# Attention steps taken in twos across chunk borders, one bias point behind the dense work, a third local query buffer, and inputs cut into slabs

## The chip, the cores and the metric

The kernel runs on one Trainium2 chip with all 8 cores. Each core computes one of the 8 sequences of the batch, with the same weights; the cores exchange nothing. The metric is the device time in microseconds of the slowest core, and the figure quoted is the median of the runs.

A core has TensorE (PE in the profile; its weight loads are listed as PEld), VectorE (DVE), ScalarE (ACT), GpSimd (POOL) and SyncE (SP). Here POOL and SP also issue all DMA transfers: POOL those that cast float32 to bfloat16 on the way, SP the plain ones.

## What is computed

One encoder layer on x of 2048 tokens by 1024 channels per core. Cut to what matters:

```python
h = x @ w_in                       # q, k, v and gate path of mixers A and B, two merge gates
ya = windowed_sink_attention(qa, ka, va, sink_a)   # 8 heads, |t-s| <= 128, ALiBi, sink logit
ya = (ya * silu(za)) @ w_proj_a
qh = axial_rope(rms_norm_heads(qb, qnorm_b)); kh = axial_rope(rms_norm_heads(kb, knorm_b))
yb = blockwise_global_attention(qh, kh, vb)        # 8 heads, all 2048 keys
yb = (yb * silu(zb)) @ w_proj_b
y = (sigmoid(ga + b_a) * ya + sigmoid(gb + b_b) * yb) @ w_out
out = layer_norm(2 ** 0.25 * x + y, ln_g, ln_b)
```

## The kernel before

The program is written as one ordered list of operations. `Sched` derives the semaphore waits from the tiles that each operation names, and every engine then runs its own operations strictly in the order of that list. So what matters is the order in which `build_program` names them.

**Stages.** A first stage (to about 85 us) loads the x slices and the first weights (`load_ws`, `load_xt`), computes q and k of mixer B with norm and rotation, all keys and all values. Then come four attention windows, one for each chunk of 512 queries, and a closing stage of dense work for the last chunk. The eight `switch` memsets on DVE (L293) mark where a buffer changes its use; three of them stand at the starts of windows 1, 2 and 3.

**Items and steps.** An item is one pair of heads of one mixer for one chunk: ("B", c, Q) has 16 steps, one for each block of 128 keys; ("A", c, Q) has 3 steps, each for 512 score columns near the diagonal. A window has 4 B items and 4 A items, 76 steps. Window 0 runs B B B A A B A A, window 1 B A B A B A A B, windows 2 and 3 A B A B A B A B. A step is: `scores` (two matmuls of 64 rows, side by side, into a pair of PSUM banks; there are two pairs, used in turn), `exp` (one ACT operation over both banks into a PT slot), for A steps `bias` (a DVE multiply of the PT slot by the exponentiated distance table BIASC), `pv` (four matmuls of 32 columns side by side into bank XBK) and `ones` (the row sums into bank YBK).

**The loop.** `batches` groups the steps: two B steps, or one A step. One turn of the loop over `all_b` (44 a window) issues: the scores and exps of the batches ahead, so that at least two steps are started; the `pv` of this batch; `ones` once four steps are owed or the item ends; at an item's end `epilogue` (DVE multiplies XBK by the gate path into O); the `bias` multiplies of the next one or two batches; `turn` (DVE transposes the sums out of YBK, 4 jobs are queued for the rest); a share of dense work (`pump`); and `tick`, which issues at most one queued DVE job and one background weight load. `quiet` holds the jobs back while an A batch is among the next two.

**Dense work.** `fill` is a queue of groups of matmuls into the banks 6 and 7, each 128x128 matmul cut into four 32-column ones while `tiled` is set. Here four such matmuls are called a quad. A group is 8 quads (`QA` queries of mixer A, `Z` gate paths, `GT` merge gates, `WO` output projection) or 4 (`PJ` branch projections). A closing operation drains each group: `QA` a DVE copy (L480); `Z` an ACT tanh and then a DVE multiply; `GT` an ACT tanh; `PJ` a DVE multiply, every second one with an add; `WO` a DVE multiply-add and a bn_stats, then the layer norm's jobs. The quads left in a window are shared evenly over the batches left in it. `window_fill(w)` queues the local queries of the next chunk (`add_qas(w + 1)`), the gates and projections of chunk w-1 (`p3_all`), the gate paths of the next chunk and the output projection. Before window 0 the queue holds the local queries of chunks 0 and 1 and the gate paths of both.

**Buffers.** QA, the local queries, has two buffers of 4 KB a partition, PT has 6 slots of 2 KB. After their last use the buffers of QB and QA take x tiles for the residual (`XB`, `xslot`, `xrg`). WROT holds two weight groups of four 256 KB pieces; `seq` lists the order in which groups are loaded, `load_wg` loads a piece when the last use of its predecessor is issued.

Of the kernel before, what the change touches and what calls it, by code (L numbers as in the profile page):

```python
# [170 lines left out]
def build_program():  # L171
    nc = bass.Bass("TRN2", target_bir_lowering=False)
    d_xT = nc.dram_tensor("xT", [4, 128, 4096], F32, kind="ExternalInput").ap()
    d_x = nc.dram_tensor("x", [SEQ, DM], F32, kind="ExternalInput").ap()
    d_ws = nc.dram_tensor("ws", [128, 8192], F32, kind="ExternalInput").ap()
    d_wg = nc.dram_tensor("wg", [7, 128, 4096], F32, kind="ExternalInput").ap()
    d_wpa = nc.dram_tensor("wpa", [128, 4096], F32, kind="ExternalInput").ap()
    d_wpb = nc.dram_tensor("wpb", [128, 4096], F32, kind="ExternalInput").ap()
    d_wo = nc.dram_tensor("wo", [128, 8192], F32, kind="ExternalInput").ap()
    d_cvec = nc.dram_tensor("cvec", [128, 20], F32, kind="ExternalInput").ap()  # L180
# [8 lines left out]
    with contextlib.ExitStack() as es:  # L189
        def sb(name, shape, dt):  # L190
            return es.enter_context(nc.sbuf_tensor(name, shape, dt))
# [8 lines left out]
        WR = sb("WR", [128, 8192], F32)  # L200
        PT = sb("PT", [128, 6, 2, 512], BF16)
        G = sb("G", [128, 5, 512], F32)
# [31 lines left out]
        QAF = QA[:].rearrange("p n c t -> p n (c t)").bitcast(F32)  # L234
        XB += [QBF[:, i, :] for i in range(3)] + [QAF[:, i, :] for i in range(2)]
        WPA = WR[:, 0:2048].bitcast(BF16).rearrange("p (c o) -> p c o", c=4)
# [8 lines left out]
        RG_SZ, RG_W, RG_T = ("RG", "SZ"), ("RG", "W"), ("RG", "T")  # L245
        RG_Q0, RG_Q1 = ("RG", "Q0"), ("RG", "Q1")
        RG_B = [("RG", "B", n) for n in range(4)]
        RG_B0, RG_B1, RG_B2 = RG_B[0:3]
        RG_Q = [RG_Q0, RG_Q1]

# [44 lines left out]
        def load_ws(kc, after=()):  # L295
            dma("pool", WS[:, kc, :], d_ws[:, kc * 1024:(kc + 1) * 1024], [RG_SZ] + list(after), [("WS", kc)])

        def load_xt(n, k0, k1, after=()):
            dma("pool", XT[:, n, k0:k1, :], d_xT[n, :, k0 * 512:k1 * 512].rearrange("p (k t) -> p k t", t=512),
                list(after), [("XT", n, k) for k in range(k0, k1)])  # L300

        def wg_piece(g, slot, f):
            dma("pool", WROT[:, slot, f, :, :],
                d_wg[g, :, f * 1024:(f + 1) * 1024].rearrange("p (k c) -> p k c", c=128), [], [("W", slot, f)])

# [172 lines left out]
        def add_qa(gi, c, n, last=True):  # L478
            def fin(bank):
                s.op("dve", lambda e: e.tensor_copy(out=QA[:, n % 2, c, :], in_=PS[:, bank, :]),  # L480
                     reads=pk(bank) + [RG_Q[n % 2]], writes=[("QA", c, n % 2)])
            fill.append((("QA", c, n), q_wrot(gi, c, n, last), fin))

# [76 lines left out]
        def xrg(t):  # L560
            return {2: RG_B0, 3: RG_B1, 4: RG_B2, 5: RG_Q0, 6: RG_Q1}.get(xslot(t), RG_T)

# [109 lines left out]
        def load_wp():  # L672
            for w_, d_, k_, n in ((WPA, d_wpa, "WPA", 4), (WPB, d_wpb, "WPB", 4), (WO, d_wo, "WO", 8)):
                for q in range(n):
                    slow.append((lambda w_, d_, k_, q: lambda: dma(
                        "pool", w_[:, q, :], d_[:, q * 1024:(q + 1) * 1024], [RG_W], [(k_, q)]))(w_, d_, k_, q))

# [7 lines left out]

        seq = [0, 1, 2] + [0, 3, 4, 5, 6, 1, 2] * 2 + [3, 4, 5, 6] * 2
        seq_n = [0]
# [67 lines left out]
        class Step:  # L755
            def __init__(self, it, kind, c, Q, idx, last):
                self.it, self.kind, self.c, self.Q, self.idx, self.last = it, kind, c, Q, idx, last
                k = st_n[0]
                st_n[0] += 1
                self.pair = 2 * (k % 2)  # L760
                self.slot = k % 6
                if kind == "B":
                    self.parts = [(idx, 0, 512)]
                else:
                    b = 4 * Q
                    ps = [[(b - 1, 0, 128), (b + 2, 128, 512)], [(b, 0, 256), (b + 3, 256, 512)],
                          [(b + 1, 0, 384), (b + 4, 384, 512)]][idx]
                    self.parts = [p_ for p_ in ps if 0 <= p_[0] < 16]
                self.lo, self.hi = self.parts[0][1], self.parts[-1][2]

            def scores(self):
                Q, c = self.Q, self.c
                for j, a, b in self.parts:
                    for h in range(2):
                        rows = slice(64 * h, 64 * h + 64)
                        js = slice(j * 128, (j + 1) * 128)
                        if self.kind == "B":
                            lh, rh = KB[rows, js], QB[rows, Q, c, a:b]
                            rd = [("KB", j), RG_B[Q]] + [("QB", t) for t in range(4 * Q, 4 * Q + 4)]
# [129 lines left out]
        def window_fill(w):  # L909
# [196 lines left out]
```

How the kernel before makes its waits and increments, by code:

```python
        def run_stream(e, engobj):  # L116
            waited = {}
            def wait(semkey, sem, val):
                if waited.get(semkey, 0) >= val:
                    return
                waited[semkey] = val
                engobj.wait_ge(sem, val)
            for o in streams[e]:
                for d in o.deps:
                    p = ops[d]
                    if p.dma:
                        wait(("d",) + p.dsem, dsems[p.dsem[0]][p.dsem[1]], p.dval)
                    elif self._need_sync(p, o):
                        wait(("e", p.eng), esem[p.eng], p.cnt)
                if o.dma:
                    sem = dsems[o.dsem[0]][o.dsem[1]]
                    if o.dval > 16:
                        wait(("d",) + o.dsem, sem, o.dval - 16)
                    o.fn(engobj).then_inc(sem, 16)
                else:
                    ins = o.fn(engobj)
                    if o.signal:
                        ins.then_inc(esem[e], 1)
            if e in DMA_POOL:
                last = {}
                for o in streams[e]:
                    if o.dma:
                        last[o.dsem] = o.dval
                for k, v in last.items():
                    wait(("d",) + k, dsems[k[0]][k[1]], v)
```

## Time and profile before

| what | value |
|---|---|
| median of 3 runs | 631.74 us (631.27 to 701.59) |
| the profiled execution | 632.53 us |
| its span on the slowest core (core 4) | 630.8 us; the 8 cores lie between 624.4 and 630.8 us |
| granted TensorE clock, mean over the span | 0.986 to 0.990 on all cores |
| busy share of the span | PE 91%, ACT 62%, DVE 60%, PEld 42%, POOL 20% |
| chain that ended last | PE 80%, issue 5%, DVE 5%, ACT 4%, DMA 4% |
| DMA | 58.14 MB, mean 92 GB/s |

The page describes one execution, on the slowest core. Its first part gives the busy time of each engine, its second cuts the span into 40 equal slices and gives the busy share in tenths. The trace behind it answers for single stretches, engines and tiles. The span and the device time differ by 1.7 us, which lie around the first and the last instruction.

### The profile page before, as it was taken

The page shows a single profiled execution, that of the slowest core. Times are in us where ns is not written, and L with a number is a line of the kernel's source. Part 1 is how long each engine was busy: PE and PEld are TensorE (multiplying, and loading weights), DVE is VectorE, ACT ScalarE, POOL GpSimd, SP SyncE. Part 2 cuts the span into 40 slices and gives each one's busy share as a digit, 9 for nine tenths or more (in the row PEclk, how much of TensorE's full clock was granted, in tenths as well). Part 3 has the DMA queues.
Part 4 walks back from the last instruction along what each step waited for, and adds up shares of the span by engine and source line. Part 5 has one row for each costly group of instructions (what it writes and reads, how often), then busy time and mean ns, then how long its engine had stood idle before and what let it go on. Part 6 is the DMA issues. An engine that isn't in the chain of part 4 may idle for free.

```text
span 630.8 us, 21781 instructions; the slowest of 8 cores (624.4 to 630.8 us)
## 1 busy us (share of the span) xinstructions
PE 577.2 (91%) x8451; PEld 263.4 (42%) x8464; DVE 375.7 (60%) x766; ACT 389.9 (62%) x515; POOL 124.2 (20%) x193
## 2 busy tenths in 40 slices
PE   2789988999999899999999999999999999999990
PEld 1256643334443434444444444444444444444440
DVE  3088871334665454447865776467577555697367
ACT  0055668888986767766857576767767787612210
POOL 3267643022011101111121111111111101021022
PEclk9889999999999999999999999999999999999996
DMA  8976906677246444343478247636962443169003
GB/s 132 167 113 104 148 16 129 107 103 119 66 61 110 59 65 66 43 66 52 58 113 171 35 86 131 107 52 123 171 163 36 104 67 53 19 171 161 3 15 120
DMA packets 26806, 58.14 MB, mean 92 GB/s; under 512 B 3024, under 2 KB 5200, under 8 KB 26448
## 3 DMA queue, kind: packets, MB, share of 16 engines
q0 software_dynamic: 21520, 39.36, 44.7%
q1 hardware_dynamic: 5184, 17.38, 8.1%
q8 instruction: 69, 1.13, 0.8%
q14 instruction: 33, 0.27, 0.2%
HBM read 86.65 MB, written 8.39 MB: 151 GB/s over the span
## 4 chain that ended last, share of the span: by engine, by line
PE 80%; issue 5%; DVE 5%; ACT 4%; DMA 4%; POOL 1%; DVEq 0%; ACTq 0%; POOLq 0%
PE PS L257 79%; ACT PT L276 3%; DMA SZ<-ws 3%; DVE QB L282 1%; DMA XT<-xT 1%; PE PS L421 1%; ACT G L276 1%; DVE STT L586 1%; DVE G L282 1%; DVE WR L279 0%; DVE QA L282 0%; POOL T L279 0%; POOL SM L279 0%; DVE TR L830 0%; ACT WR L276 0%
## 5 line engine op out<-in xcount | busy, mean ns | idle before, releaser
L276 ACT ACTIVATE PT<-PS 128x1024 bf16<-128x1024 f32 (+1 forms) x304 | 293.6, 1018 | 85.5 <-PE PS L257 84.7
L257 PE MATMUL PS<-XT,WROT 128*32 128x512 bf16 (+1 forms) x3174 | 220.2, 379 | 5.8 <-DVE G L282 3.7
L257 PEld LDWEIGHTS PS<-XT,WROT 128*32 128x32 bf16 (+1 forms) x3176 | 96.0, 97 | 88.7 <-issue 10.0
L286 POOL DMA_DIRECT2D WROT<-wg x100 | 53.5, 536 | 325.2 <-PE PS L257 317.2
L257 PE MATMUL PS<-PT,VX 128*32 128x512 bf16 (+3 forms) x1376 | 97.7, 358 | 1.2 <-ACT WR L276 0.7
L257 PE MATMUL PS<-QB,KB 64*128 64x512 bf16 x512 | 81.0, 381 | 7.1 <-ACT PT L276 6.4
L276 ACT ACTIVATE G<-PS,CVH 128x512 f32<-128x512 f32 x64 | 44.1, 689 | 60.4 <-PE PS L257 60.4
L282 DVE SCALAR_TENSOR_TENSOR G<-G,PS 128x512 f32<-128x512 f32 x64 | 43.0, 681 | 64.1 <-PE PS L257 62.3
L257 PE MATMUL PS<-SZ,XT 128*128 128x384 bf16 (+1 forms) x249 | 57.3, 374 | 16.0 <-DMA XT<-xT 15.7
L257 PE MATMUL PS<-SZ,WR 128*32 128x512 bf16 (+1 forms) x830 | 64.4, 379 | 2.6 <-ACT G L276 2.0
L257 PE MATMUL PS<-WR,T 128*32 128x512 bf16 (+1 forms) x734 | 60.7, 379 | 0.8 <-DVE SZ L282 0.5
L257 PE MATMUL PS<-PT,ONES 128*32 128x256 bf16 (+1 forms) x1216 | 47.3, 272 | 1.5 <-issue 1.5
L282 DVE SCALAR_TENSOR_TENSOR SZ<-G,PS 128x512 bf16<-128x512 f32 x32 | 21.9, 685 | 44.6 <-ACT G L276 22.8
L257 PEld LDWEIGHTS PS<-PT,VX 128*32 128x32 bf16 x1376 | 22.2, 94 | 59.1 <-issue 56.7
L257 PEld LDWEIGHTS PS<-QB,KB 64*128 64x128 bf16 x512 | 18.2, 93 | 66.4 <-issue 64.5
L279 DVE TENSOR_TENSOR O<-PS,SZ 128x512 f32<-128x512 f32 x32 | 22.0, 688 | 35.1 <-PE PS L257 34.9
L257 PEld LDWEIGHTS PS<-SZ,XT 128*128 128x128 bf16 x256 | 24.9, 102 | 38.9 <-issue 23.0
L257 PEld LDWEIGHTS PS<-PT,ONES 128*32 128x32 bf16 x1216 | 32.2, 97 | 16.9 <-issue 1.7
L257 PEld LDWEIGHTS PS<-SZ,WR 128*32 128x32 bf16 (+1 forms) x832 | 26.8, 97 | 28.0 <-issue 5.0
L279 POOL TENSOR_TENSOR WR<-WR 128x320 f32<-128x320 f32 x32 | 33.0, 1054 | 25.9 <-DVE WR L279 25.9
L257 PEld LDWEIGHTS PS<-WR,T 128*32 128x32 bf16 (+1 forms) x736 | 26.6, 97 | 27.0 <-issue 1.5
L279 POOL TENSOR_TENSOR SM<-SM,NHALF 128x1 f32<-128x1 f32 x16 | 12.3, 767 | 122.4 <-DVE SM L595 115.1
(68 smaller groups left out, 455.5 us busy)
## 6 DMA issues: line engine op xcount, KB each, us to landing
WROT<-wg POOLq DMA_DIRECT2D x100, 256.0 KB, 5.1
T<-x SPq DMA_DIRECT2D x8, 512.0 KB, 6.5
out<-T SPq DMA_DIRECT2D x8, 512.0 KB, 3.6
QB<-x SPq DMA_DIRECT2D x6, 512.0 KB, 5.7
out<-QB SPq DMA_DIRECT2D x6, 512.0 KB, 4.5
SZ<-ws POOLq DMA_DIRECT2D x8, 256.0 KB, 8.1
XT<-xT POOLq DMA_DIRECT2D x2, 1024.0 KB, 10.5
WR<-wo POOLq DMA_DIRECT2D x8, 256.0 KB, 7.0
```

Of the source, the lines that this page charges most:

```text
L257: s.op("pe", lambda e: e.matmul(out, lhsT=lhsT, rhs=rhs, start=start, stop=stop, skip_group_check=skip), reads=reads, writes=writes)
L276: s.op("act", lambda e: e.activation(out=out, in_=in_, func=func, **kw), reads=reads, writes=writes)
L279: s.op(eng, lambda e: e.tensor_tensor(out=out, in0=in0, in1=in1, op=op), reads=reads, writes=writes)
L282: s.op("dve", lambda e: e.scalar_tensor_tensor(out=out, in0=in0, scalar=scalar, in1=in1, op0=op0, op1=op1), reads=reads, writes=writes)
L286: s.op(eng, lambda e: e.dma_start(out=out, in_=in_), reads=reads, writes=writes, dma=True)
L421: s.op("pe", (lambda o_, i_: lambda e: e.transpose(o_, i_, IDENT[:]))(o_, i_), reads=[("QO", i), ("IDENT",), RG_W], writes=pk(bk))
L586: s.op("dve", lambda e: e.bn_stats(out=STT[:, st, 6 * h:6 * h + 6], in_=xh), reads=[("XB", i, h), rg], writes=[("STT", st, h)])
```

## The change

Six edits.

1. `batches` takes two steps at a time whatever their kind and across item borders, so a batch can be the last step of one item and the first of the next (76 steps, 38 batches a window).
2. The loop starts exactly the next batch, then finishes this one step by step (`finish`: `pv`, `ones`, `epilogue` where the item ends). If the first of the two steps ends its item, the dense share goes between the two steps' `pv`. The `bias` multiplies of the next batch come once, behind the dense share, and only for that batch.
3. `quiet` is set for the middle of the dense share only, if the next batch has an A step; the job of `tick` is always issued.
4. QA has a third buffer, PT falls from 6 slots to 4. The queries of chunk 2 are computed before window 0's other dense work is through, those of chunk 3 in window 1, none in window 2; one weight group less is loaded.
5. The x tile of t = 15 is loaded at the start of window 3 and not after it.
6. The host lays xT, ws, wg, wpa, wpb and wo out as slabs of [128, 1024] float32 that are contiguous in HBM, where a 4 KB row of a piece had followed the last one at a pitch of 16 KB (xT, wg, wpa, wpb) or 32 KB (ws, wo). Bytes and destinations are the same.

```diff
-    d_xT = nc.dram_tensor("xT", [4, 128, 4096], F32, kind="ExternalInput").ap()
+    d_xT = nc.dram_tensor("xT", [4, 4, 128, 1024], F32, kind="ExternalInput").ap()
-    d_ws = nc.dram_tensor("ws", [128, 8192], F32, kind="ExternalInput").ap()
-    d_wg = nc.dram_tensor("wg", [7, 128, 4096], F32, kind="ExternalInput").ap()
+    d_ws = nc.dram_tensor("ws", [8, 128, 1024], F32, kind="ExternalInput").ap()
+    d_wg = nc.dram_tensor("wg", [7, 4, 128, 1024], F32, kind="ExternalInput").ap()
...
-        PT = sb("PT", [128, 6, 2, 512], BF16)
+        PT = sb("PT", [128, 4, 2, 512], BF16)
-        QA = sb("QA", [128, 2, 4, 512], BF16)
+        QA = sb("QA", [128, 3, 4, 512], BF16)
...
-            dma("pool", XT[:, n, k0:k1, :], d_xT[n, :, k0 * 512:k1 * 512].rearrange("p (k t) -> p k t", t=512),
+            dma("pool", XT[:, n, k0:k1, :].rearrange("p (j k) t -> p j (k t)", k=2),
+                d_xT[n, k0 // 2:k1 // 2].rearrange("j p c -> p j c"),
                 list(after), [("XT", n, k) for k in range(k0, k1)])
...
-        seq = [0, 1, 2] + [0, 3, 4, 5, 6, 1, 2] * 2 + [3, 4, 5, 6] * 2
+        seq = [0, 1, 2] + [0, 3, 4, 5, 6, 1, 2] + [3, 4, 5, 6, 1, 2] + [3, 4, 5, 6] * 2
...
         for c in range(4):
-            add_qa(g_qa, c, 1)
+            add_qa(g_qa, c, 1, False)
+        for c in range(4):
+            add_qa(g_qa, c, 2)
...
         def batches(steps):
             out, i = [], 0
             while i < len(steps):
-                n = 1 if steps[i].kind == "A" else 2
-                out.append(steps[i:i + n])
-                i += n
+                out.append(steps[i:i + 2])
+                i += 2
             return out
...
             if w == 3:
-                switch(RG_Q0)
-                for t in range(9, 12):
+                switch(RG_Q[1])
+                switch(RG_Q[2])
+                for t in (9, 10, 11, 15):
                     background((lambda t: lambda: load_x(t))(t))
-            if w < 3:
-                add_qas(w + 1)
+            if w == 1:
+                add_qas(3)
...
+        def finish(st):
+            st.pv()
+            st.ones()
+            return epilogue(st.kind, st.c, st.Q) if st.last else None
+
+        def dense_part(n):
+            pump(n // 2)
+            step_jobs()
+            pump(n - n // 2)
+
         for i, (w, bt) in enumerate(all_b):
             if i < len(closing):
                 closing[i]()
-            while started < len(all_b) and sum(len(b_) for _, b_ in all_b[i + 1:started]) < 2:
-                start_batch(all_b[started][1])
-                started += 1
-            for st in bt:
-                st.pv()
-            owed.extend(bt)
-            if len(owed) == 4 or bt[-1].last:
-                for st in owed:
-                    st.ones()
-                owed.clear()
-            if bt[-1].last:
-                turn = epilogue(bt[-1].kind, bt[-1].c, bt[-1].Q)
-            for k in (i + 1, i + 2):
-                if k < len(all_b) and k not in biased and (k == i + 1 or not all_b[i + 1][1][-1].last):
-                    biased.add(k)
-                    for st in all_b[k][1]:
-                        st.bias()
-            if bt[-1].last:
-                turn()
+            after = all_b[i + 1][1] if i + 1 < len(all_b) else []
+            start_batch(after)
+            quiet[0] = any(st.kind == "A" for st in after)
             rem = sum(len(f[1]) for f in fill) + (len(cur[0][1]) - cur[0][4] if cur[0] is not None else 0)
-            share = rem * weights[i] / left_b[w] + carry
+            share = rem / left_b[w] + carry
             n_mm = int(share)
             carry = share - n_mm
-            left_b[w] -= weights[i]
-            pump(n_mm // 2)
-            step_jobs()
-            pump(n_mm - n_mm // 2)
-            quiet[0] = any(k < len(all_b) and all_b[k][1][0].kind == "A" for k in (i + 1, i + 2))
+            left_b[w] -= 1
+            if bt[0].last:
+                turn = finish(bt[0])
+                turn()
+                dense_part(n_mm)
+                for st in bt[1:]:
+                    finish(st)
+            else:
+                turn = [finish(st) for st in bt][-1]
+                if turn:
+                    turn()
+                dense_part(n_mm)
+            for st in after:
+                st.bias()
+            quiet[0] = False
             tick()
...
-        switch(RG_Q1)
-        load_x(15)
```

## Rows read from the trace of the kernel before

**Rows 1.** Waits of TensorE over the span: us in total, times, longest.

```profile
PE PS L257 <- DMA XT<-xT: 15.7, 4, 11.1
PE PS L257 <- ACT PT L276: 7.2, 17, 1.1
PE PS L257 <- DVE G L282: 4.3, 4, 1.7
```

**Rows 2.** Busy us (x instructions) of each engine by stage, clock, DMA share, GB/s.

```profile
86.00:191.00 105.00, 96.44 (x1589) 41.95 (x1591) 47.53 (x101) 87.71 (x108) 19.44 (x33) 1.00 0.53 90
191.00:317.30 126.30, 120.61 (x2128) 53.07 (x2124) 71.91 (x158) 87.59 (x100) 16.46 (x30) 1.00 0.46 65
317.30:443.50 126.20, 126.20 (x2246) 56.56 (x2238) 83.44 (x170) 87.20 (x101) 17.59 (x32) 1.00 0.58 102
443.50:551.00 107.50, 104.00 (x1802) 46.67 (x1790) 65.66 (x144) 79.08 (x89) 11.12 (x19) 1.00 0.47 88
551.00:631.00 80.00, 62.51 (x290) 28.01 (x288) 56.05 (x101) 14.30 (x19) 14.51 (x17) 0.93 0.39 93
```

**Rows 3.** Timeline of TensorE in window 1, a turn of two B steps.

```profile
263.00 0.62 PE L257 MATMUL PS<-PT,VX 128*32 128x512 bf16 x8
263.44 0.61 PE L257 MATMUL PS<-PT,ONES 128*32 128x256 bf16 x16
263.87 1.69 PE L257 MATMUL PS<-XT,WROT 128*32 128x512 bf16 x28
265.49 0.61 PE L257 MATMUL PS<-QB,KB 64*128 64x512 bf16 x4
```

**Rows 4.** Timeline of TensorE in window 1, a turn of one A step.

```profile
282.85 0.39 PE L257 MATMUL PS<-QA,KA 64*128 64x256 bf16 x4
283.17 0.40 PE L257 MATMUL PS<-PT,VX 128*32 128x384 bf16 x8
283.40 0.50 PE L257 MATMUL PS<-PT,ONES 128*32 128x256 bf16 x12
283.72 1.69 PE L257 MATMUL PS<-XT,WROT 128*32 128x512 bf16 x28
285.34 0.39 PE L257 MATMUL PS<-QA,KA 64*128 64x384 bf16 x4
```

**Rows 5.** Timeline of ScalarE, then TensorE, in window 0, two turns of B steps.

```profile
165.90 3.88 ACT L276 ACTIVATE PT<-PS 128x1024 bf16<-128x1024 f32 x4 [0.20 <-PE PS L257]
169.90 0.60 ACT L276 ACTIVATE G<-PS 128x512 f32<-128x512 f32 x1
170.69 3.88 ACT L276 ACTIVATE PT<-PS 128x1024 bf16<-128x1024 f32 x4 [0.19 <-PE PS L257]
...
165.36 0.61 PE L257 MATMUL PS<-QB,KB 64*128 64x512 bf16 x4
...
170.15 0.60 PE L257 MATMUL PS<-QB,KB 64*128 64x512 bf16 x4
```

**Rows 6.** Timeline of TensorE in window 0, first and last of four A turns.

```profile
151.37 0.39 PE L257 MATMUL PS<-QA,KA 64*128 64x384 bf16 x4
...
157.64 0.60 PE L257 MATMUL PS<-QB,KB 64*128 64x512 bf16 x4
```

**Rows 7.** Timeline in window 1 where a bias multiply held DVE back.

```profile
278.69 0.69 DVE L279 TENSOR_TENSOR PT<-PT,BIASC 128x1024 bf16<-128x1024 bf16 x1 [1.14 <-ACT PT L276]
279.31 1.28 DVE L282 SCALAR_TENSOR_TENSOR G<-G,PS 128x512 f32<-128x512 f32 x2
...
280.13 0.40 PE L257 MATMUL PS<-XT,WROT 128*32 128x512 bf16 x4 [1.15 <-DVE G L282]
```

**Rows 8.** Groups of instructions by form: busy us, mean ns | idle before.

```profile
L282 DVE SCALAR_TENSOR_TENSOR G<-G,PS 128x512 f32<-128x512 f32 x64 | 43.0, 681 | 64.1 <-PE PS L257 62.3 <-ACT PT L276 1.7
L279 DVE TENSOR_TENSOR PT<-PT,BIASC 128x1024 bf16<-128x1024 bf16 x40 | 27.0, 687 | 6.5 <-ACT PT L276 6.3
L279 DVE TENSOR_TENSOR O<-PS,SZ 128x512 f32<-128x512 f32 x32 | 22.0, 688 | 35.1 <-PE PS L257 34.9
L282 DVE SCALAR_TENSOR_TENSOR SZ<-G,PS 128x512 bf16<-128x512 f32 x32 | 21.9, 685 | 44.6 <-ACT G L276 22.8 <-PE PS L257 21.4
L276 ACT ACTIVATE G<-PS 128x512 f32<-128x512 f32 x32 | 19.2, 599 | 11.1 <-PE PS L257 10.6
L830 DVE STREAM_TRANSPOSE TR<-PS 128x256 f32<-128x256 f32 x32 | 14.1, 440 | 0.0
```

**Rows 9.** DMA queues from 52 to 66 us: packets, MB, share of 16 engines.

```profile
q0 software_dynamic: 857, 1.58, 76.9%
```

**Rows 10.** The same from 151 to 163 us, in which LNG and LNB land.

```profile
q0 software_dynamic: 576, 1.57, 62.4%
```

**Rows 11.** The same from 98 to 112 us, with two x tiles on SP's queue.

```profile
q1 hardware_dynamic: 288, 1.05, 20.7%
```

**Rows 12.** Timeline of SP's queue at the start of window 2.

```profile
334.02 3.28 SPq L286 DMA_DIRECT2D T<-x  x2
```

**Rows 13.** DMA issues: KB each, us to landing.

```profile
T<-x SPq DMA_DIRECT2D x8, 512.0 KB, 6.5
```

More of the change, by code:

```diff
@@ L234, in build_program @@
         QAF = QA[:].rearrange("p n c t -> p n (c t)").bitcast(F32)
-        XB += [QBF[:, i, :] for i in range(3)] + [QAF[:, i, :] for i in range(2)]
+        XB += [QBF[:, i, :] for i in range(3)] + [QAF[:, i, :] for i in range(1, 3)]
         WPA = WR[:, 0:2048].bitcast(BF16).rearrange("p (c o) -> p c o", c=4)
@@ L245, in build_program @@
         RG_SZ, RG_W, RG_T = ("RG", "SZ"), ("RG", "W"), ("RG", "T")
-        RG_Q0, RG_Q1 = ("RG", "Q0"), ("RG", "Q1")
         RG_B = [("RG", "B", n) for n in range(4)]
         RG_B0, RG_B1, RG_B2 = RG_B[0:3]
-        RG_Q = [RG_Q0, RG_Q1]
+        RG_Q = [("RG", "Q", n) for n in range(3)]
         s = Sched(nc)
@@ L295, in load_ws @@
         def load_ws(kc, after=()):
-            dma("pool", WS[:, kc, :], d_ws[:, kc * 1024:(kc + 1) * 1024], [RG_SZ] + list(after), [("WS", kc)])
+            dma("pool", WS[:, kc, :], d_ws[kc], [RG_SZ] + list(after), [("WS", kc)])
         def load_xt(n, k0, k1, after=()):
-            dma("pool", XT[:, n, k0:k1, :], d_xT[n, :, k0 * 512:k1 * 512].rearrange("p (k t) -> p k t", t=512),
+            dma("pool", XT[:, n, k0:k1, :].rearrange("p (j k) t -> p j (k t)", k=2),
+                d_xT[n, k0 // 2:k1 // 2].rearrange("j p c -> p j c"),
                 list(after), [("XT", n, k) for k in range(k0, k1)])
@@ L303, in wg_piece @@
             dma("pool", WROT[:, slot, f, :, :],
-                d_wg[g, :, f * 1024:(f + 1) * 1024].rearrange("p (k c) -> p k c", c=128), [], [("W", slot, f)])
+                d_wg[g, f].rearrange("p (k c) -> p k c", c=128), [], [("W", slot, f)])
         bg = []
@@ L479, in fin @@
             def fin(bank):
-                s.op("dve", lambda e: e.tensor_copy(out=QA[:, n % 2, c, :], in_=PS[:, bank, :]),
-                     reads=pk(bank) + [RG_Q[n % 2]], writes=[("QA", c, n % 2)])
+                s.op("dve", lambda e: e.tensor_copy(out=QA[:, n % 3, c, :], in_=PS[:, bank, :]),
+                     reads=pk(bank) + [RG_Q[n % 3]], writes=[("QA", c, n % 3)])
             fill.append((("QA", c, n), q_wrot(gi, c, n, last), fin))
@@ L560, in xrg @@
         def xrg(t):
-            return {2: RG_B0, 3: RG_B1, 4: RG_B2, 5: RG_Q0, 6: RG_Q1}.get(xslot(t), RG_T)
+            return {2: RG_B0, 3: RG_B1, 4: RG_B2, 5: RG_Q[1], 6: RG_Q[2]}.get(xslot(t), RG_T)
         x_next = {0: 3, 1: 4, 2: 5, 3: 6, 4: 7, 5: 8, 6: 12, 7: 13, 8: 14}
@@ L675, in load_wp @@
                     slow.append((lambda w_, d_, k_, q: lambda: dma(
-                        "pool", w_[:, q, :], d_[:, q * 1024:(q + 1) * 1024], [RG_W], [(k_, q)]))(w_, d_, k_, q))
+                        "pool", w_[:, q, :], d_[q], [RG_W], [(k_, q)]))(w_, d_, k_, q))
         def s_post(p):
@@ L760, in __init__ @@
                 self.pair = 2 * (k % 2)
-                self.slot = k % 6
+                self.slot = k % 4
                 if kind == "B":
@@ L780, in scores @@
                         else:
-                            lh, rh = KA[rows, js], QA[rows, Q % 2, c, a:b]
-                            rd = [("KA", j), ("QA", c, Q % 2), RG_Q[Q % 2]]
+                            lh, rh = KA[rows, js], QA[rows, Q % 3, c, a:b]
+                            rd = [("KA", j), ("QA", c, Q % 3), RG_Q[Q % 3]]
                         mm(PS[:, self.pair + h, a:b], lh, rh, True, True, rd, pk(self.pair + h))
@@ L880, in build_program @@
         all_b = [(w, bt) for w, its in enumerate(windows) for bt in batches(make(its))]
-        weights = [1.0 for _ in all_b]
-        left_b = [sum(x for x, (w, _) in zip(weights, all_b) if w == k) for k in range(4)]
+        left_b = [sum(w == k for w, _ in all_b) for k in range(4)]
         def start_batch(bt):
@@ L975, in build_program @@
         s_rope(15, sbk[15])
-        started = 1
         carry = 0.0
-        owed = []
-        biased = set()
+        def finish(st):
[6 more added lines that the diff above has]
+            pump(n - n // 2)
         for i, (w, bt) in enumerate(all_b):
@@ L1045, in _pack, with _slabs @@
     return np.ascontiguousarray(m.reshape(128, k * len(cols)))
+def _slabs(m):
+    return np.ascontiguousarray(m.reshape(128, -1, 1024).transpose(1, 0, 2))
 def _const_tables():
@@ L1071 @@
     QA_, KA_, VA_, ZA_, QB_, KB_, VB_, ZB_, GA_, GB_ = 0, 512, 640, 768, 1280, 1792, 1920, 2048, 2560, 3584
-    ws = _pack(w, _pair_idx(QB_) + _cols(KB_, 128) + _cols(VA_, 128) + _cols(VB_, 128) + _cols(KA_, 128))
+    ws = _slabs(_pack(w, _pair_idx(QB_) + _cols(KB_, 128) + _cols(VA_, 128) + _cols(VB_, 128) + _cols(KA_, 128)))
     groups = [_pair_idx(QA_), _pair_idx(ZB_), _pair_idx(ZA_)]
@@ L1075 @@
         groups.append(_cols(GA_ + 256 * g, 256) + _cols(GB_ + 256 * g, 256))
-    wg = np.stack([np.concatenate([_pack(w, g[128 * f:128 * f + 128]) for f in range(4)], axis=1) for g in groups], axis=0)
+    wg = np.stack([np.stack([_pack(w, g[128 * f:128 * f + 128]) for f in range(4)], axis=0) for g in groups], axis=0)
     rows = np.array(_pair_idx(0), dtype=np.int64)
     every = _cols(0, DM)
-    wpa = _pack(np.asarray(w_proj_a, np.float32)[0][rows], every)
-    wpb = _pack(np.asarray(w_proj_b, np.float32)[0][rows], every)
-    wo = _pack(np.asarray(w_out, np.float32)[0], every)
+    wpa = _slabs(_pack(np.asarray(w_proj_a, np.float32)[0][rows], every))
+    wpb = _slabs(_pack(np.asarray(w_proj_b, np.float32)[0][rows], every))
+    wo = _slabs(_pack(np.asarray(w_out, np.float32)[0], every))
     cvec = np.zeros((128, 20), np.float32)
@@ L1100 @@
         m = dict(shared)
-        m["xT"] = np.ascontiguousarray(x[b].T.reshape(8, 128, 4, 512).transpose(2, 1, 0, 3).reshape(4, 128, 4096))
+        m["xT"] = np.ascontiguousarray(x[b].T.reshape(4, 2, 128, 4, 512).transpose(3, 0, 2, 1, 4).reshape(4, 4, 128, 1024))
         m["x"] = np.ascontiguousarray(x[b])
```

6 lines of the change are left out of this document (3 added, 3 removed).

## The prediction

> **What bounds the kernel now.** I read the waits of TensorE first: of what it waited for, 15.7 us is the first x and weight slices landing, 7.2 us is exps and 4.3 us a DVE operation that drains a dense bank [rows 1]. Then busy time by stage [rows 2]. The five rows are windows 0 to 3 and the closing stage. In window 2 TensorE is busy for all 126.2 us. In windows 1 and 3 it is idle for 5.7 and 3.5 us, 9.2 together. In window 0 it is idle for 8.6 of 105 us, with ACT busy for 87.7.
>
> Third, the timeline inside windows. A turn of two B steps with 7 quads runs from 263.00 to 265.49 up to its next scores, and the values follow 0.54 behind the scores [rows 3]. Values, sums and dense quads explain it: 7 quads start at 263.87 and the scores at 265.49, 1.62 us, so a quad is 0.213 us (512 columns) and 0.13 remain; the two steps' scores are 2 x 0.213 and 0.11 remain. A turn of one A step shows the same remainders: scores to values 0.32 = 0.213 + 0.11, dense to the next scores 1.62 for 7 quads [rows 4]. So each turn pays 0.25 us for going from 32-column to 64-row matmuls and back, whatever it holds. A step costs 0.213 scores + 0.213 values + 0.107 sums = 0.533 us. Test on window 2: 76 x 0.533 = 40.5, 44 turns x 0.25 = 11.0, and 352 quads (32 queries, 192 gates and projections, 64 gate paths, 64 output) x 0.213 = 75.0; sum 126.5 against 126.2 measured [rows 2]. Windows 1 to 3 are thus TensorE's count of turns and quads plus stalls.
>
> Window 0 is different: two B turns take 4.79 us (165.36 to 170.15), of which ACT is busy 3.88 + 0.60 and waits 0.2 [rows 5]. TensorE would need 2 x (0.53 + 0.43 + 0.21 + 0.14 + 4 x 0.213) = 4.3. There ACT sets the pace.
>
> **The change part by part**, against the profiled execution (632.53 us, 0.8 above the median; span 630.8 and 1.7 around it).
>
> *Fewer turns.* 38 instead of 44 a window. In windows 1 to 3: 18 x 0.25 = **-4.5 us**.
>
> *Queries of chunk 2 in window 0, of chunk 3 in window 1.* Window 2 loses 32 quads: 32 x 0.213 = **-6.8 us**; window 1 exchanges one set for the other. Window 0 gets the 32: about 5.5 quads a turn. A B turn then needs 0.53 + 0.43 + 0.21 + 0.14 + 5.5 x 0.213 = 2.48 on TensorE where it took 2.40, so 29 undisturbed turns cost +2.6: ACT's time hides most of the added work, and queries drain over DVE. The A turns took 157.64 - 151.37 = 6.27 for four, 1.57 each [rows 6], 12 of them 18.8 us; six pairs x 2.48 = 14.9, so -3.9. Window 0 in sum **-1.3 us**. Without ACT's cover the quads would cost 6.8 there; that end stays in the range.
>
> *Sums at every turn, PT of four slots.* The same quads, in another order; both are 32-column matmuls and no remainder stands between them at 263.44 [rows 3]. An exp writes a slot whose values were issued ahead of its own scores, so no new wait. 0.
>
> *Bias behind the dense work, one side: stalls that go.* Now the bias multiply stands ahead of the drains and waits for its exp; at 278.69 DVE had been idle for 1.14 us on it, two drains followed, and TensorE waited 1.15 us for a bank [rows 7]. Behind the dense work this can't happen. Of the 9.2 us idle in windows 1 and 3 I take 2 to stay: **-7.2 us** (bounds 0 and -9.2).
>
> *The other side: stalls that come.* The values of a batch wait for its bias, which is now last in DVE's queue. In window 1 a turn is 0.53 + 0.43 + 0.21 + 0.14 + 8.4 x 0.213 = 3.1 us. From the start of a batch's scores its exps run from 0.54 to 2.48 (165.36 to 165.90, then 2 x 0.97 [rows 5]), its values are due at 3.1 + 0.53 = 3.63 and 3.95. Case one, no drain late in the share (gates drain over ACT alone, 128 of 320 quads): biases 1.51 to 2.2 and 2.48 to 3.17, no stall. Case two, a gate path ends in the share: its tanh (0.60) stands behind the exps, until 3.1, its multiply (0.69) until 3.8, the biases (2 x 0.69) until 4.5 and 5.2 [rows 8]: values 0.9 late, then 0.35 more, 1.25 us. Case three, projections, 0.68 each and 0.69 for the add: 0 to 1.3 by where they end. 29 batches hold an A step (6, 7, 8, 8 by window). Some 17 (60%) meet a drain, at 0.7 on average: **+12 us**. Bounds: nothing, and 29 x 1.25 = 36. Queued behind the late bias are the job of `tick` and the next item's O multiply; TensorE's scores for the next batch are ahead of it, so ACT goes on.
>
> *Item ends inside a batch.* 13 of them (A items, or B15 with A0) put only the dense share between the O multiply and transpose (0.69 + 0.44) and the next values; today scores lie between too. With 1.2 to 1.8 us of share I take **+1 us** (0 to 13 x 0.7 = 9).
>
> *Slabs.* Only the first stage waits for loads, 15.7 us. The software queue's packets took 0.769 x 16 x 14 / 857 = 0.201 us with weights at a 16 KB pitch [rows 9], and 0.624 x 16 x 12 / 576 = 0.208 in the stretch in which the contiguous LNG and LNB land [rows 10]. No gain shows: 0. The other bound is SP's contiguous x tiles without a cast, 0.207 x 16 x 14 / 288 = 0.161 [rows 11]: 20% of the 24 us of the first loads, -4.8 us. The Trainium skill (DMA: Bandwidth & Descriptors, Latency and other measured facts) speaks against a gain: copies of tiles lose little at a row pitch of 512 KiB (207 GB/s against 214) and much only at megabytes; an estimate from it is 3% of the wait, 0.5 us. This trace has no copy that differs in pitch alone.
>
> *Moved and dropped transfers.* One weight group less (4 x 256 KB); DMA is busy for half of each window, no window's TensorE waits for it. The x tile of t = 15 goes ahead of weight pieces in the background list, one turn later for them, where a piece has two groups, over 30 quads, of time; on SP it waits only for the memset. Its use is in the closing stage, so it moves nothing there. The x tile of t = 3 is requested 334.0 - 317.3 = 17 us into window 2 [rows 12] and lands about 6.5 us later [rows 13], 23; it would be needed at 56 quads, 6.7 turns x 3.1 = 21 us. The jobs that free its buffer no longer rest in `tick`, so it is asked for sooner. I take 0, at worst +5.
>
> Closing stage: the same work, 0.
>
> Sum: -4.5 - 6.8 - 1.3 - 7.2 + 12 + 1 = -6.8; 632.5 - 6.8 = 625.7, less 0.8 for the median: about **625 us**.
>
> **The rivals.**
> *The biases fit.* Few drains fall late, or DVE catches up within the share; for it speaks that window 2 has no stall today with DVE 66% busy. Then +12 + 1 becomes +2: 614 us. With the slabs' whole bound, 609. Chance 0.27.
> *DVE becomes the bound at A steps (other side).* An A item asks DVE for 3 x 0.69 + 0.69 + 0.44 = 3.2 us [rows 8], its four jobs and the drains on top. It now passes in 1.5 turns, 4.7 us, where it took 3 turns of some 2.5 [rows 4]. If each of the 29 batches loses 1.25 and each of 13 item ends 0.7, +45 replaces +13: 657 us. It decides from about 0.9 us a batch on: +26 + 9 in place of 13, 647. For it: a wait on one DVE operation already held a bank for 1.15 us [rows 7]. Against: four batches in ten meet only gates. The Trainium skill (TensorE: Matmul & The Clock Gate, Part 1) calls DVE strictly in-order; by that the bias can't overtake a drain, and row 278.69 agrees, as the drains behind it waited. Chance 0.10.
> *Nothing moves.* ACT covers none of window 0's new quads, so it pays 6.8 - 3.9 = +2.9 and not -1.3, and the new stalls come to 18 and not 13: 625 + 4.2 + 5 = 634 us. It lies within 2%. Chance 0.18.
> *Forecast,* 615 to 634: 0.45.
>
> **How the numbers follow.** The range reaches past the first rival, without most of the slabs' gain, and past the third: 611 to 638, 8 in 10. A measurement tells about 2% from no change: 619.1 and 644.4 are the marks. Below the first: 0.27 and a little of the forecast's low end, 0.30. Above the second 0.10. Within 0.60.
>
> **What the profile after would show.** 38 turns a window. Window 2 near 118.2 us plus its stalls (40.5 + 9.5 + 320 x 0.213), window 1 the same floor, window 3 near 104, window 0 near 104. TensorE's waits should list DVE PT, hardly present now, with 10 to 15 us, and DVE G near nothing. The waits for XT should stay near 15.7 us; fewer would mean that the slabs count. Wrong would be the forecast if the remainder of 0.25 a turn grows with alternating values and sums, if window 0 grows beyond 106 us, or if waits for DVE PT and the O multiply pass 25 us.

## The result: slower, 647.8 us

The changed kernel takes 647.83 us (median of 4 runs, 647.64 to 648.76) against 631.5 us for the kernel before on the same chip: a ratio of 1.0267, interval 1.0254 to 1.028. The forecast was 625 us, with 611 to 638 as its range, so the time lies outside it and on the other side. Whatever the kernel, in some runs one half of the chip runs slower; where such runs move an experiment's median by 1 us or more, the median of its other runs is given (three runs of x8, two of x11: 645.9 and 644.7 us).

Busy times of each engine by stage in the changed kernel, in the columns of [rows 2]: window 0 with what stands ahead of its first turns, windows 1, 2 and 3, the closing stage.

```profile
79.40:193.80 114.40, 104.66 (x1737) 47.21 (x1738) 54.88 (x119) 90.02 (x111) 20.47 (x34) 1.00 0.48 83
193.80:324.00 130.20, 120.50 (x2114) 53.58 (x2110) 72.21 (x155) 88.60 (x101) 16.66 (x30) 1.00 0.43 68
324.00:454.40 130.40, 122.90 (x2118) 53.88 (x2114) 77.66 (x163) 87.71 (x100) 15.81 (x28) 0.98 0.45 83
454.40:566.00 111.60, 104.83 (x1772) 46.33 (x1768) 63.30 (x142) 78.56 (x88) 11.22 (x19) 0.97 0.43 93
566.00:647.00 81.00, 64.51 (x328) 28.79 (x320) 57.63 (x103) 14.33 (x19) 14.49 (x17) 0.92 0.33 85
```

Windows 1 and 2 take 130 us each where they took 126, window 3 and the closing stage together 5.5 more (from the last window's memset to the end of the span, 192.8 against 187.3). TensorE is idle for 9.7, 7.5 and 6.8 us in them, against 5.7, 0 and 3.5 [rows 2], and its granted clock is 0.98 and 0.97 in the last two, where it was 1.00. Only the first stage is shorter. The same DVE memset ends it in both kernels, first before, then after:

```profile
83.06 0.06 DVE L293 MEMSET SCR<- 128x1 f32 x1 [1.23 <-PE PS L257]
```

```profile
79.35 0.06 DVE L292 MEMSET SCR<- 128x1 f32 x1 [1.23 <-PE PS L256]
```

What TensorE waited for after (us in total, times, longest), to be held against [rows 1]:

```profile
PE PS L256 <- DVE PT L278: 19.2, 16, 2.1
PE PS L256 <- DMA XT<-xT: 13.9, 3, 11.3
PE PS L256 <- ACT G L275: 4.5, 7, 1.1
PE PS L256 <- DVE G L281: 3.5, 6, 0.8
```

The first line is new: values waiting for the bias multiply of their PT slot. Turns without an A step are as short as the prediction's sum makes them. This is one in window 0 with 5 quads, 163.46 to 165.84:

```profile
163.46 0.60 PE L256 MATMUL PS<-QB,KB 64*128 64x512 bf16 x4
...
164.65 1.25 PE L256 MATMUL PS<-XT,WROT 128*32 128x512 bf16 x20
...
165.84 0.64 PE L256 MATMUL PS<-QB,KB 64*128 64x512 bf16 x4
```

2.38 us, and 0.53 + 0.43 + 0.21 + 0.14 + 5 x 0.213 is 2.38. Now the longest turn with A steps, in window 3 (timeline of TensorE and DVE):

```profile
510.26 1.29 DVE L281 SCALAR_TENSOR_TENSOR G<-G,PS 128x512 f32<-128x512 f32 x2
...
511.65 0.69 DVE L278 TENSOR_TENSOR T<-G 128x512 bf16<-128x512 f32 x1
512.26 1.29 DVE L278 TENSOR_TENSOR PT<-PT,BIASC 128x1024 bf16<-128x1024 bf16 x2
...
513.10 0.40 PE L256 MATMUL PS<-PT,VX 128*32 128x128 bf16 x8 [1.88 <-DVE PT L278]
...
514.02 2.61 PE L256 MATMUL PS<-XT,WROT 128*32 128x512 bf16 x28
...
516.57 1.04 PE L256 MATMUL PS<-QB,KB 64*128 64x512 bf16 x4
```

Two drains and an add of the last turn's projections run until 512.3, the two biases only behind them, and the values stand for 1.88 us. Then 28 dense matmuls take 2.6 us that took 1.7 at other times. The stretches around it, on this core 3 (PE, PEld, DVE, ACT, POOL, then the clock):

```profile
508.00:511.00 3.00, 3.00 (x56) 1.30 (x52) 1.72 (x4) 2.33 (x3) 0.53 (x1) 1.00 0.99 229
511.00:514.00 3.00, 1.03 (x26) 0.54 (x28) 2.90 (x6) 1.73 (x2) 0.00 (x0) 1.00 0.48 98
514.00:517.00 3.00, 3.00 (x40) 1.09 (x32) 0.77 (x5) 0.00 (x0) 0.00 (x0) 0.61 0.00 0
517.00:520.00 3.00, 3.00 (x46) 1.49 (x44) 1.68 (x4) 2.52 (x3) 0.53 (x1) 0.82 0.02 5
```

TensorE was busy for 1.03 of 3 us, and in the 3 us that follow the granted clock is 0.61, close to the lower of its two levels (1.2 of 2.4 GHz). Here the stall is paid for a second time, but this is no rule. All eight cores wait 1.88 us at this place, and on the other seven the clock stays at its upper level and the 28 matmuls take 1.70 us. Core 4:

```profile
511.00:514.00 3.00, 1.03 (x20) 0.32 (x22) 2.90 (x7) 1.73 (x2) 0.00 (x0) 1.00 0.90 182
514.00:517.00 3.00, 3.00 (x60) 1.55 (x63) 1.07 (x6) 0.57 (x1) 0.00 (x0) 1.00 0.04 5
```

At the end of window 2 all eight wait 2.1 us for a bias, and on six of them the clock falls behind it. One such stretch costs about 1.7 us: window 2 takes 130.4 us on cores 3 and 6, which have one at its start, and 128.7 or 128.8 on the other six. What decides which core is hit is not shown.

### The profile page after: what moved, and what is told of

It reads as the page before. It is cut to its first block, busy times and chain, and to the rows that moved or that the text cites. A ratio compares the mean times of both kernels' runs of the same rounds, so it can differ in the third digit from the quotient of the medians.

```text
span 647.2 us, 21812 instructions; the slowest of 8 cores (640.8 to 647.2 us)
## 1 busy us (share of the span) xinstructions
PE 580.0 (90%) x8464; PEld 265.0 (41%) x8464; DVE 374.2 (58%) x766; ACT 391.5 (60%) x515; POOL 123.5 (19%) x189
## 4 chain that ended last, share of the span: by engine, by line
PE 76%; DVE 8%; issue 7%; ACT 4%; DMA 4%; POOL 1%; DVEq 0%; ACTq 0%; POOLq 0%
PE PS L256 75%; DMA SZ<-ws 2%; DVE PT L278 2%; ACT G L275 2%; ACT PT L275 1%; DVE QB L281 1%; DMA XT<-xT 1%; DVE G L281 1%; DVE TR L832 1%; PE PS L421 1%; DVE STT L586 1%; DVE SS L404 0%; DVE T L278 0%; DVE O L278 0%; DVE WR L278 0%
## 5 line engine op out<-in xcount | busy, mean ns | idle before, releaser
L256 PEld LDWEIGHTS PS<-XT,WROT 128*32 128x32 bf16 (+1 forms) x3176 | 97.4, 98 | 91.2 <-issue 11.7
L256 PE MATMUL PS<-PT,VX 128*32 128x512 bf16 (+3 forms) x1376 | 112.7, 361 | 21.8 <-DVE PT L278 19.2
L285 POOL DMA_DIRECT2D WROT<-wg x96 | 51.3, 536 | 336.1 <-PE PS L256 331.2
L256 PE MATMUL PS<-PT,ONES 128*32 128x256 bf16 (+1 forms) x1216 | 87.4, 274 | 1.1 <-issue 1.1
L256 PEld LDWEIGHTS PS<-PT,VX 128*32 128x32 bf16 x1376 | 34.3, 95 | 97.1 <-issue 82.5
L256 PE MATMUL PS<-SZ,WR 128*32 128x512 bf16 (+1 forms) x832 | 65.8, 379 | 5.9 <-ACT G L275 4.5
L256 PE MATMUL PS<-SZ,XT 128*128 128x384 bf16 (+1 forms) x256 | 56.0, 363 | 14.8 <-DMA XT<-xT 13.9
L256 PEld LDWEIGHTS PS<-SZ,XT 128*128 128x128 bf16 x256 | 24.1, 100 | 36.7 <-issue 19.8
```

The costliest lines, as they stand in the source:

```text
L256: s.op("pe", lambda e: e.matmul(out, lhsT=lhsT, rhs=rhs, start=start, stop=stop, skip_group_check=skip), reads=reads, writes=writes)
L285: s.op(eng, lambda e: e.dma_start(out=out, in_=in_), reads=reads, writes=writes, dma=True)
```

## The experiments

Theory 1: the bias is late, since it queues on DVE behind the drains of the dense share. Theory 2: pairs of A steps ask DVE for too much, wherever the bias stands. Times are medians. The kernel before, measured beside them, took 630.9 us (x1 to x4), 630.95 (x5 to x8), 630.7 (x9, x10) and 630.5 (x11, x12).

| kernel | us | ratio to before, interval |
|---|---|---|
| x1 bias ahead of the dense share | 629.91 | 0.9988 (0.9972 to 1.0004) |
| x2 A steps single, bias late | 678.22 | 1.0763 (1.0741 to 1.0784) |
| x3 before + slabs | 627.15 | 0.9947 (0.9932 to 0.9962) |
| x4 before + third buffer | 633.78 | 1.0048 (1.0031 to 1.0065) |
| x5 before + slabs + third buffer | 637.14 | 1.0085 (1.0056 to 1.0113) |
| x6 x1 with two buffers | 632.61 | 1.0029 (1.0015 to 1.0043) |
| x7 bias in the middle of the share | 634.36 | 1.0049 (1.0032 to 1.0066) |
| x8 A steps single, bias ahead | 645.42 | 1.0229 (1.0205 to 1.0252) |
| x9 no bias | 621.19 | 0.9837 (0.9805 to 0.9868) |
| x10 bias split, ahead and middle | 632.8 | 1.0031 (1.0018 to 1.0043) |
| x11 values half a share later, bias late | 645.3 | |
| x12 values half a share later, bias in the middle | 637.6 | 1.011 (1.0093 to 1.0128) |

**x1, the bias ahead of the dense share.**

```diff
                 turn = finish(bt[0])
                 turn()
+                for st in after:
+                    st.bias()
                 dense_part(n_mm)
...
                 if turn:
                     turn()
+                for st in after:
+                    st.bias()
                 dense_part(n_mm)
-            for st in after:
-                st.bias()
```

> The changed kernel with one edit: the bias multiplies of the next batch are issued ahead of the dense share (behind the transpose of the sums) and not behind it; pairs, third buffer and slabs stay. Theory 1 (the bias is late because it queues behind the drains): TensorE's 19.2 us of waits for DVE PT fall under 4 us, the stretches at the 1.2 GHz level behind them go too, the time falls by 15 us or more, to 622 to 633 us, with some of it given back as waits for a bank (DVE G, now 3.5 us, up to 10). Theory 2 (taking A steps in pairs asks DVE for too much in too short a time, wherever the bias stands): waits change their name only, and the time stays above 641 us.

Measured 629.9 us, 17.9 less than the changed kernel. Its waits of TensorE:

```profile
PE PS L256 <- DMA XT<-xT: 14.3, 3, 11.4
PE PS L256 <- DVE G L281: 6.3, 4, 2.0
PE PS L256 <- ACT G L275: 4.5, 7, 1.1
...
PE PS L256 <- DVE PT L278: 1.0, 2, 0.5
```

Waits for DVE PT fall from 19.2 to 1.0 us, those for DVE G rise from 3.5 to 6.3. Theory 1 holds, theory 2 falls. The place of one DVE operation in the list is worth more than the whole loss of the change. The expectation that the stretches at the lower clock go too was only partly met: one is left in window 3 of the slowest core (mean clock 0.98). They aren't what the 17.9 us consist of: core 7 of the changed kernel and core 5 of x1 have the upper clock through all four windows and take 640.8 and 622.6 us, 18.2 apart.

**x2 and x8, single A steps.** Both take `batches` back to one A step a batch; x8 has x1's edit too.

```diff
-                out.append(steps[i:i + 2])
-                i += 2
+                n = 1 if steps[i].kind == "A" else 2
+                out.append(steps[i:i + n])
+                i += n
```

> The changed kernel with one edit: A steps are taken one at a time again (44 turns a window), the bias stays behind the dense share. Theory 1 (late bias): the values of each A step still wait for a multiply that stands behind the drains, and the exp of a single step is early, so the waits for DVE PT stay at 10 us or more; with 24 turns x 0.25 = 6 us on top the time is 640 to 652 us. Theory 2 (pairing): the waits go under 4 us and the time falls to 630 to 636 us.

> The changed kernel with single A steps and the bias ahead of the dense share, that is x1 without pairs. x1 measured 629.9 and x2 (single, late) 678.2. If pairs are worth their turns, 24 x 0.25 = 6 us: 636. If a single A batch one step ahead is the worse partner for ACT and DVE (one exp to cover a whole turn, the next one not started), above 642. If pairing itself was the burden, below 630.

x2 is at 678.2 us, above both ranges, with 33.3 us of waits for DVE PT and the lower clock in all four windows (0.96, 0.99, 0.95, 0.96). x8 is at 645.4: the bias alone is worth 32.8 us here. Pairs against single steps: 678.2 to 647.8 with the bias late, 645.4 to 629.9 with it ahead. That is 30 and 15 us, far more than 24 turns x 0.25 = 6. So in this loop the pairs don't cause the loss, they save time. The likely reason is read from the program and not tested: both kernels start exactly one batch ahead, and a batch of one A step gives exp and bias one step's work as cover, where the loop before always had two steps started.

**x3, the slabs alone**, is the host's layout and the five load expressions of edit 6, on the kernel before.

> The kernel before with the slabs alone. The first stage of the changed kernel ended at 79.35 us where it had ended at 83.06. If that is the slabs' doing, this one's first stage ends near 79.4 and the time is 3.7 us below before, 627.8 us. If the prediction was right that the pitch doesn't matter, the time is that of before, 631.5, and the 3.7 us come from elsewhere.

Measured 627.15 us, 3.8 below before. The first stage ends at 80.63:

```profile
80.63 0.06 DVE L293 MEMSET SCR<- 128x1 f32 x1 [1.23 <-PE PS L257]
```

The software queue from 2.5 to 26.5 us, the loads that the first stage waits for (packets, MB, share of 16 engines), before and in x3:

```profile
q0 software_dynamic: 1793, 3.18, 92.0%
```

```profile
q0 software_dynamic: 1986, 3.41, 94.3%
```

A packet took 0.920 x 384 / 1793 = 0.197 us before and 0.943 x 384 / 1986 = 0.182 us here, 8% less. Part of this is smaller packets: per MB the queue took 111 and 106 us, 4% less. All eight cores agree in sign (0.188 to 0.207 us a packet before, 0.180 to 0.186 in x3). In the later weight loads the packets are no shorter: 0.201 us from 52 to 66 us before [rows 9], and 0.233 in x3 from 50 to 64:

```profile
q0 software_dynamic: 871, 1.60, 90.6%
```

So the gain is shown for the first loads alone. The first stage lasts 79.0 to 83.6 us on the eight cores before and 79.4 to 80.6 in x3, by the median 81.5 and 79.9; the time goes by the slowest core, so the narrower spread counts too. On the profiled cores the first stage gives 2.4 us, and 1.2 in window 1 and 1.6 behind window 2 come on top. Those two aren't shown to be the slabs' doing: most cores before already had window 1 and the end as short as x3 (125.1 and 185.6 to 185.8 us).

**x4 and x5, the third buffer in the loop before.** Both have the buffer and its order of dense work, PT with 5 slots, sums every turn, and IDENT, GQK, SS and RS as parts of R. x5 adds the slabs and never holds the job of `tick` back.

> The kernel before with the third query buffer and its order of dense work alone: A steps single, bias two batches ahead, old layout in HBM. To fit, PT has 5 slots, the sums are issued every turn, and four small tables share the buffer R. By the prediction's term window 2 loses 32 quads, 6.8 us, and window 0 gains 32 that ACT's pace hides in part (+2.6 of 6.8): 627 us. If ACT hides none of them: 631.5. If the earlier queries push window 0's dense work so that it stalls: above 634.

> The kernel before with the slabs, the third query buffer and the jobs of the tick never held back, but A steps single and their bias two batches ahead as before (PT 5 slots, sums every turn, small tables in R). It is the changed kernel without pairs and without the late bias. The slabs alone measured 627.15. The third buffer alone took 5.4 us more in window 0 and gave 3 us back in windows 1 and 2. If the third buffer is a loss in itself, 628.5 to 632 us; if its loss came from jobs held back around A batches, 622 to 626.

633.8 and 637.1 us, each above what was expected if part of the work were hidden, and x5 above both of its ranges: in this loop the buffer costs 2.9 us, and in x5 10.0 over the slabs alone. Window 0 grows from 107.9 to 113.3 and 114.0 us, window 2 falls only from 126.2 to 124.1 and 124.4. In x4 tile t = 3 adds residual rows that are not its own, because its x tile is listed for loading behind its use. With window 2's queries gone, the output projection of that tile came forward, and the jobs that free its buffer rest around A batches. That is what edit 3 is needed for; the work done is the same. Window 1 is longer by 3 us on the profiled core of x5, by 1.7 in the median of the cores (126.9 against 125.1 in x3); which of its small edits does that is open.

**x6, x1 with two buffers**, the dense work and the loads in their old order and 6 slots of PT.

> The kernel of x1 (pairs, bias ahead of the dense share, slabs) with two query buffers and the dense work where it was before. x1 measured 629.9. If the third buffer costs, this one is at 622 to 627 us, below the slabs alone (627.15), because 24 turns fewer are 6 us. If pairs cost as much as they save, 627 to 630. If the third buffer gave x1 its 6.8 us in window 2, this one is above 633.

632.6 us, in none of the ranges, so in the loop with pairs the third buffer is worth 2.7 us. Window 2 of x1 and of x6:

```profile
314.20:438.50 124.30, 120.42 (x2118) 53.01 (x2113) 77.53 (x162) 87.38 (x100) 15.85 (x28) 1.00 0.46 87
```

```profile
314.70:445.70 131.00, 127.72 (x2254) 56.77 (x2250) 80.34 (x169) 87.58 (x100) 17.64 (x32) 1.00 0.46 91
```

6.7 us for 32 quads, as the prediction's 6.8. Window 0 is 109.0 against 108.3 us on these two cores, but that of x6 holds a stretch at the lower clock; by the median of the eight cores it is 108.5 against 106.0. So ACT's pace hides 4.3 of 6.8 us there. x6 also shows what the new loop with an early bias is worth against the loop before: 632.6 against 627.15 with slabs alone, a loss of 5.5 us in spite of 24 turns fewer. Its window 2 takes 130.9 us on every core, where it took 126.2 with the same dense work and six turns more. TensorE waits for 2.8 us in it, 2.1 of them for DVE G, where it had waited for nothing, and its busy time is 127.7 where the prediction's sum gives 40.5 + 9.5 + 75.0 = 125.0. Which part of the loop (pairs, one batch ahead, the bias ahead of the share, the jobs' places) does this, no run separates.

**x7 and x10, the bias in other places.** In x7 both multiplies stand behind `step_jobs()` in `dense_part`; in x10 the first step's stands ahead of the share and the second's there.

```diff
         def dense_part(n):
+            for st in after[:1]:
+                st.bias()
             pump(n // 2)
             step_jobs()
+            for st in after[1:]:
+                st.bias()
             pump(n - n // 2)
```

> The changed kernel with the bias multiplies in the middle of the dense share: behind the drains of its first half, ahead of those of its second. Theory 1 (each drain ahead of the bias delays the values, each bias ahead of a drain holds a bank until the exp ends at 2.48 us of the turn): a middle place loses less than either end, the waits for DVE PT under 5 us and those for DVE G under 4: 622 to 630 us. If a bias that waits for its exp is what holds banks wherever it stands, the same as x1: 629 to 632.

> The changed kernel with the bias of the next batch's first step ahead of the dense share and that of its second in the middle of it. First measured 629.9 (x1), middle 634.4 (x7), last 647.8. If what is left in x1 is a bank held while DVE waits for the second exp (6.3 us of waits for DVE G), the split takes 2 to 5 us of it away: 625 to 628 us. If drains ahead of a bias cost as much as a bias ahead of drains, 629 to 633.

634.4 and 632.8 us. Ahead 629.9, split 632.8, middle 634.4, behind 647.8: ahead is best and behind by far the worst, and my guess of an optimum in the middle was wrong. Split and middle lie within each other's intervals. In x7 waits for DVE PT are 7.5 us and those for DVE G still 4.1.

**x9, no bias.** The last two lines of the loop, `for st in after: st.bias()`, are taken out.

> The changed kernel without the bias multiplies: mixer A's scores stay unscaled by distance and unmasked, so its outputs are others. All else is as in the changed kernel. If the late bias is the whole loss, waits for DVE PT are gone, TensorE's clock stays at its upper level through windows 1 to 3, and the time is at or under that of x1 (629.9): what lies between is what a bias costs even in front of the dense share. Theory 1: 620 to 628 us. If A pairs lose time for another reason (O multiply and transpose in the midst of a batch, the density of drains), the time stays above 634.

621.2 us, 26.6 below the changed kernel: 0.92 us for each of the 29 batches with an A step. 17.9 of them are its place, 8.7 are what the multiplies cost even in the better one. With no bias at all TensorE still waits for banks:

```profile
PE PS L256 <- ACT G L275: 4.5, 7, 1.1
PE PS L256 <- DVE G L281: 3.1, 5, 0.8
```

**x11 and x12, the values later.** In a turn whose batch has an A step, half of the dense share goes ahead of its values; x12 has the bias of x7 as well.

```diff
+            if any(st.kind == "A" for st in bt):
+                pump(n_mm // 2)
+                n_mm -= n_mm // 2
             if bt[0].last:
```

> The changed kernel with the bias where it is, behind the dense share, but in a turn whose batch has an A step half of the dense share stands ahead of that batch's values. That gives the late bias 0.9 us more. No bias at all measured 621.2. If the loss is lateness against the moment the values are due (theory 1), most of it goes: waits for DVE PT from 19.2 to under 6 us, 626 to 633 us. If the loss is DVE's load in a pair turn, the later values make the next turn's chain later too, and the time stays above 640.

> The same with the bias in the middle of the dense share too (x7, 634.4, with values 0.9 us later). By theory 1 the waits for DVE PT (7.5 us in x7) go under 1 us and what stays is banks: 624 to 628 us, level with or below the slabs alone (627.15). If later values cost elsewhere (the O multiply and transpose meet fewer dense matmuls behind them), 630 or more.

In x11 waits for DVE PT do fall to 6.1 us, as theory 1 had it, but the time is 645.3 us, as the other branch had it, and for a reason that neither named:

```profile
PE PS L256 <- DVE O L278: 10.1, 9, 2.2
PE PS L256 <- DVE PT L278: 6.1, 7, 1.1
```

Where an item ends inside a batch, the next item's values wait for the O multiply and the transpose. With only half a share between the two, that wait, 0.4 us in the changed kernel, becomes 10.1. x12 has 1.6 us for DVE PT, 10.8 for DVE O and 637.6 us. The slack given to one DVE operation was taken from another.

The fastest version that keeps all the work is x3, 627.15 us: the kernel before with the slabs.

## Why the prediction was wrong

The memsets mark the stages on every core. Their lengths, medians of the eight cores in us:

| kernel | first stage | window 0 | window 1 | window 2 | window 3 and closing |
|---|---|---|---|---|---|
| before | 81.5 | 107.9 | 125.1 | 126.2 | 185.7 |
| x3 slabs alone | 79.9 | 107.9 | 125.1 | 126.2 | 185.7 |
| x6 new loop, bias ahead | 79.1 | 106.0 | 125.4 | 130.9 | 186.3 |
| x1 third buffer too | 79.4 | 108.5 | 124.8 | 124.0 | 187.2 |
| after, bias behind | 79.6 | 114.3 | 130.2 | 128.7 | 191.4 |
| x9 no bias | 79.9 | 107.6 | 123.1 | 122.1 | 184.6 |

The sum had -6.8 us; 16.9 were measured (647.8 against 630.9). The gap of 23.7 us has three parts. The late bias with the item ends was +13 and is 17.9: 4.9 us. The slabs were 0 and are -3.8. The other terms, turns, queries, window 0 and stalls that go, were -19.8, and x1, which has all of them and no late bias, shows -1.0 + 3.8 = +2.8: 22.6 us. x1 has the bias ahead of the drains, where it may keep stalls that a late one ends. But x9, with no bias at all, shows only -9.5 + 3.8 = -5.7 (621.2 against 630.7), so at least 14.1 of the 19.8 did not come. Most of the miss is savings that did not come.

*Stalls that go, -7.2:* wrong, and this is the largest term that failed. I put the 9.2 us of idle time in windows 1 and 3 down to a bias that holds DVE, from one place of 1.15 us [rows 7]. Without any bias (x9) TensorE waits 7.6 us for banks over the span, against 6.3 for the same two causes before. Of these, 4.5 are the gate's tanh queued on ACT behind two exps: a projection needs the bank after 4 quads, 0.86 us, and two exps take 1.94. Nothing in the change shortens that. The sum also had no new stall for a bank in window 2, and x6 has 2.8 us of waits there.

*Stalls that come, +12:* the mechanism was right, as case two and three have it. The count was too, 16 waits where I had 17. Their length was not: 1.2 us each and not 0.7, so 19.2 us where I had 12.

*Fewer turns, 0.25 us each:* the size of one turn is right. Turns without an A step and without a wait for a bank match the sum, and alternating values and sums cost next to nothing. But the 4.5 us in windows 1 to 3 show in no window: x6 takes 0.3, 4.7 and 0.6 us more than x3 there. In window 2 the sum of TensorE's work is 2.7 us short for x6 where it closed for the kernel before; what fills this is open.

*Queries in other windows:* -6.8 us in window 2 measured as 6.7 by x1 against x6. In window 0 they were to cost 2.6 us and cost 2.5 by the medians of the same two. The 3.9 us from its A turns came only in part: x6 is 1.9 below x3. The cores of x6 lie apart there, from 104.2 to 108.6 us, so both figures are rough. The third buffer's step holds, in the loop with pairs only.

*Slabs, 0:* wrong. They are worth 3.8 us. I had compared packets at a 16 KB pitch with a stretch that only partly held contiguous ones, of another kind, at a time when nothing waited. The rows of the first 24 us, from the same queue, would have been the base; the bound of -4.8 held. The estimate from the Trainium skill (DMA: Bandwidth & Descriptors, Latency and other measured facts), 0.5 us from copies without a cast at pitches of 512 KiB and more, is short too: with casting loads at 16 and 32 KB the first stage is 1.6 us shorter by the median, and the measurement decides.

*Item ends inside a batch, +1:* 0.4 us, but only because the bias wait stood in front. x11 shows the 10 us that were near my upper bound of 9.

*The rivals.* What happened lies nearest to the one on the other side, DVE as the bound at A steps, at 647, the number of its sum. It got 0.10. Its mechanism is the one that x1 shows, but the agreement in the number is luck. It had 0.9 us a batch and 9 for item ends on top of savings of 19.8. The place of the bias costs 17.9 / 29 = 0.62 us a batch, the item ends 0.4 in all, and the savings did not come. The 0.92 us a batch of x9 are another thing, the whole price of the multiplies. One of my signs of being wrong came true: window 0 grew by 6.4 us, where the mark of 106 us stood for 1, and 5.8 of the 6.4 are the late bias (x1 against after).

## What to carry to other kernels

In a program whose engines run in list order, an operation that another engine needs at a known moment belongs ahead of work that only frees buffers, even where it then stands idle for its own input: the waits for held banks grew by 2.8 us when it came first, and the kernel lost 17.9 when it came last. Give the slack that you hand to one such operation a price at the next one on the same engine, since in x11 9.7 of the 13.1 us saved came back as another wait. And take a transfer's price from the stretch in which something waits for it.

## What the runs showed of the hardware

A wait of TensorE of 1.9 to 2.1 us can be followed by a stretch at the lower clock, and need not be. Behind the wait of 2.1 us at the end of window 2 six of eight cores had one, behind that of 1.88 us in window 3 one of eight. That one, core 3, had been busy for 1.03 of 3 us, and so had core 4, whose clock stayed at 1.00. On core 3 the clock was 0.61 and then 0.82 in 3 us each, and 28 dense matmuls took 2.6 us and not 1.7. One stretch cost about 1.7 us of a window. Single A steps with a late bias (x2) had 0.95 to 0.99 in every window. And 4 KB rows read at a pitch of 16 or 32 KB took 0.197 us a packet in the first loads, contiguous ones 0.182, of which smaller packets explain about half (111 and 106 us a MB); in later weight loads contiguous rows were no faster (0.233 against 0.201).
